# Projection of a hybrid encoder block: the ssm inputs of a token block turned by one DMA in place of TensorE transposes

## The chip, the cores and the metric

The kernel runs on the 8 cores of one Trainium2 chip. Each core takes one of the 8 sequences of the batch (4096 tokens, 1024 channels) with all weights; the cores exchange nothing. The metric is the device time of the slowest core in microseconds. It was 1876.46 us before the change (median of 3 runs, the fastest 1875.04).

## What is computed

The reference is one encoder layer. Cut to what matters here:

```python
h = rmsnorm(x, norm1_g)
q, k, v, u, g_attn, g_ssm = split(h @ w_in)           # 512, 128, 128, 512, 1024, 1024 columns
attn = windowed_gqa(rope(q), rope(k), v, sink)        # |i-j| <= 128, 8 heads, 2 kv heads
ssm = bidirectional_s5(u, ...)                        # 32 groups of 16 channels, 64 complex states each, both ways
x = x + (sigmoid(g_attn) * (attn @ w_attn_branch) + sigmoid(g_ssm) * (ssm @ w_ssm_branch)) @ w_out
x = x + (silu(h2 @ w_ffn_gate) * (h2 @ w_ffn_up)) @ w_ffn_down     # h2 = rmsnorm(x, norm2_g)
y = rmsnorm(x, norm_f_g)
```

The change concerns `u`, the 512 ssm inputs of each token. The scan does not go token by token: it takes 16 tokens as a chunk (256 chunks) and works with matrices of 16 tokens x 16 channels = 256 rows, which are two contraction steps of 128 (`kt`), one for each half chunk of 8 tokens x 16 channels.

## The kernel before, in words

Each engine has a program of its own, written out by hand and ordered by semaphores; nothing is scheduled by a tool. The stages follow each other: projection (0 to 205 us), attention together with the making of the scan's tables (to about 405), scan together with the gates (to about 695), merge (to about 955), feed-forward.

**The projection** goes over 32 tiles of 128 tokens, `for i in range(NT)` in `pe_proj`, `act_proj` and `dve_proj`. For tile i: SP loads x (L1643, four buffers, so three to four tiles ahead); ACT squares and sums it; DVE scales it (L328); TensorE turns it (L335) and DVE copies it into `hTb`, one of two buffers of 8 tiles (L340); TensorE makes q, k and v (L408, L410); DVE and ACT apply the rotation and copy; TensorE turns q and k (L421, L422), DVE and ACT copy them to `QT` (L1072) and `KT` (L809).

Eight tiles are a **block** (1024 tokens). Its ssm inputs are made while the next block's tiles run; `u_tiles(i)` gives what stands at the end of tile i. There are eight **u tiles** (blk, j): eight matmuls of 128x512 each (L436) for the tokens j, j+8, j+16, ... of the block. Even j goes to PSUM bank 6 and is copied by ACT (L816), odd j to bank 7, copied by DVE (L1079), both into `Ucm`, a single buffer [128 eight-token half chunks, 32 groups, 8 tokens, 16 channels]. A u tile waits until the copy of the one before it in the same bank is done. Then come four steps j = 8 to 11 of eight TensorE transposes each (L449): `Ucm` is turned group by group into PSUM, and ACT (L820, even j) and DVE (L1083, odd j) copy it to `X`. That copy also sorts the half chunks: even ones to kt = 0, odd ones to kt = 1, so that `X[:, kt, g, :]` is contiguous. Steps 8 and 9 of a block stand at the end of the tile with i % 8 = 7, steps 10 and 11 at the end of the next. The first copies of the next block into `Ucm` wait for the last transposes (`utr_done`). The last block's eight u tiles and four steps come after the 32 tiles, with nothing of the projection beside them.

**SP's queue** in this stage: the x loads in order of tiles; a spill of a finished `hTb` to DRAM (L1656, 2 MB) at t = 12, 20, 28 and after the loop; some constants; after the loop the move of half of `KT` to the second key buffer (L1680), which the attention stage needs: POOL clears the rows left behind by it (L1522) before TensorE may start. POOL's own queue brings two of the gate weights (L344) when the last x tile has been turned.

**Then the attention stage** starts. Beside the attention, POOL multiplies (L1537, L1538) and DVE sums (L1261, `total`) the scan's tables, TensorE turns them and SP stores them. POOL waits for `utr_done` before its first product, as one of the buffers, `pa2[1]`, lies inside `Ucm`; so does `Cb`, a table that DVE copies (L1323) before the first sum. TensorE's first attention output waits for the copies to `X`, whose banks it takes. The small `sink_split` pieces (L1102, L1105, L1188) stand between DVE's last u copies.

**The scan** reads `X` twice per group: as the moving operand of eight matmuls of 256 columns in `S(g)` (L613), and as the stationary operand of four matmuls in `O(g)` (L628).

Of the kernel before, what the change touches and what calls it, by code (L numbers as in the profile page):

```python
# [8 lines left out]
F32 = mybir.dt.float32  # L9
# [28 lines left out]
def build():  # L38
# [32 lines left out]
    with st:  # L71
# [4 lines left out]
        def sem(name):  # L76
            return st.enter_context(nc.semaphore(name))
# [67 lines left out]
        Ucm = view(R2 + 49408, [32, 8, 16])  # L145
        X = view(R3, [32, 2, 256]).rearrange("p g k c -> p k g c")
        ropet = C("rope").rearrange("p (i j) -> p i j", j=24)
# [9 lines left out]
        def u_tiles(i):  # L157
            blk, r = i // 8 - 1, i % 8
            if blk < 0:
                return []  # L160
            if r == 0:
                return [(blk - 1, 10), (blk - 1, 11)] if blk >= 1 else []
            return [(blk, j) for j in ((0, 1), (2, 3), (4,), (5,), (6,), (7,), (8, 9))[r - 1]]


        def tr_bank(i):
            return 6 if i < 8 and i % 2 else 0

        def X_bank(blk, j):
            return (6, 7, 5, 3)[j - 8] if blk == 3 else 6 + j % 2  # L170

# [26 lines left out]
        raw = [view(R4 + 24832 + i * 2048, [2, 2, 256]) for i in range(2)]  # L198
        pa2 = [view(o, [2, 16, 16], F32) for o in (R4 + 28928, R2 + 50432)]
        pb2 = [view(R4 + 30976 + i * 2048, [2, 16, 16], F32) for i in range(2)]  # L200
# [64 lines left out]
        u_done, ucm_act, ucm_dve = sem("u_done"), sem("ucm_act"), sem("ucm_dve")  # L265
        utr_done, X_dve, X_act = sem("utr_done"), sem("X_dve"), sem("X_act")

# [119 lines left out]
        def pe_proj():  # L387
# [36 lines left out]
            def u_tile(blk, j):  # L424
                hb = hTb[blk % 2]
                if j < 8:
                    m, pu = blk * 4 + j // 2, bank(6 + j % 2)
                    if j < 2:
                        if blk >= 1:
                            PE.wait_ge(X_dve if j else X_act, 2 * blk)  # L430
                    else:
                        PE.wait_ge(ucm_dve if j % 2 else ucm_act, m)
                    if blk == 0 and j == 0:
                        PE.wait_ge(wu_in, 128)
                    for k in range(8):
                        ins = PE.matmul(pu, lhsT=hb[:, k, j:1024:8], rhs=wA[:, k, 768:1280], start=k == 0, stop=k == 7)  # L436
                    ins.then_inc(u_done, 1)
                else:
                    g4, pX = j - 8, bankb(X_bank(blk, j))
                    PE.wait_ge(ucm_act, 4 * (blk + 1))  # L440
                    PE.wait_ge(ucm_dve, 4 * (blk + 1))
                    if g4 >= 2 and blk < 3:
                        PE.wait_ge(X_dve if j % 2 else X_act, 2 * blk + 1)
                    if g4 == 2 and blk == 3:
                        PE.wait_ge(QT_done, NT)
                        PE.wait_ge(KT_done, NT)
                    for gi in range(8):
                        g = g4 * 8 + gi
                        ins = PE.transpose(pX[:, gi * 128:(gi + 1) * 128], Ucm[:, g].rearrange("p s h -> p (s h)"), ident_b)  # L449
                    ins.then_inc(utr_done, 1)  # L450

# [10 lines left out]
            qk_tr(NT - 1)  # L462
            u_tile(2, 10)
            u_tile(2, 11)
            for j in range(12):
                u_tile(3, j)

        def pe_attn():
# [13 lines left out]
            def out(it):  # L482
                n, kvh = its[it]
                dl = taps(n)
                pO = bank(3 + it % 2)
                if it == 0:
                    PE.wait_ge(X_dve, 8)
                    PE.wait_ge(X_act, 8)
# [111 lines left out]
        def pe_scan():  # L600
            def S(g):
                T = tabr[g % 4]
                PE.wait_ge(tb_in[g % 4], 48 * (g // 4 + 1))
                if g == 1:
                    PE.wait_ge(th_done, 8)
                if g >= 2:
                    PE.wait_ge(mod_done, 2 * (g - 1))
                for d in range(2):
                    pS = bank(4 + 2 * (g % 2) + d)
                    for v in range(2):  # L610
                        for kt in range(2):
                            c0 = kt * 512 + d * 256 + v * 128
                            ins = PE.matmul(pS[:, v * 256:(v + 1) * 256], lhsT=T[:, c0:c0 + 128], rhs=X[:, kt, g, :],  # L613
                                            start=kt == 0, stop=kt == 1)
                ins.then_inc(S_done, 1)

            def O(g):
# [6 lines left out]
                for cb in range(2):  # L624
                    cs = slice(cb * 128, (cb + 1) * 128)
                    o = pY[:, cb * 256:(cb + 1) * 256]
                    for kt in range(2):
                        PE.matmul(o, lhsT=X[:, kt, g, cs], rhs=T[:, 2048 + kt * 256:2304 + kt * 256], start=kt == 0, stop=False)  # L628
                    for d in range(2):
# [169 lines left out]
        def act_proj():  # L799
# [11 lines left out]
            def u_tile(blk, j):  # L811
                if j < 8:
                    A.wait_ge(u_done, blk * 8 + j + 1)
                    if blk >= 1 and j == 0:
                        A.wait_ge(utr_done, 4 * blk)
                    A.copy(out=Ucm[:, :, 7 - j, :], in_=bank(6).rearrange("p (g h) -> p g h", g=32)).then_inc(ucm_act, 1)  # L816
                else:
                    g4 = j - 8
                    A.wait_ge(utr_done, 4 * blk + g4 + 1)
                    A.copy(out=X[:, :, g4 * 8:(g4 + 1) * 8, blk * 64:(blk + 1) * 64],  # L820
                           in_=bankb(X_bank(blk, j)).rearrange("p (g c k) -> p k g c", g=8, k=2)).then_inc(X_act, 1)

# [42 lines left out]
            A.activation(out=esf, in_=C("sink"), func=AF.Exp).then_inc(es_exp, 1)  # L865
            u_tile(2, 10)
            for j in range(0, 12, 2):
                u_tile(3, j)
# [178 lines left out]
        def dve_proj():  # L1047
# [26 lines left out]
            def u_tile(blk, j):  # L1074
                if j < 8:
                    DV.wait_ge(u_done, blk * 8 + j + 1)
                    if blk >= 1 and j == 1:
                        DV.wait_ge(utr_done, 4 * blk)
                    DV.tensor_copy(out=Ucm[:, :, 7 - j, :], in_=bank(7).rearrange("p (g h) -> p g h", g=32)).then_inc(ucm_dve, 1)  # L1079
                else:  # L1080
                    g4 = j - 8
                    DV.wait_ge(utr_done, 4 * blk + g4 + 1)
                    DV.tensor_copy(out=X[:, :, g4 * 8:(g4 + 1) * 8, blk * 64:(blk + 1) * 64],  # L1083
                                   in_=bankb(X_bank(blk, j)).rearrange("p (g c k) -> p k g c", g=8, k=2)).then_inc(X_dve, 1)

# [143 lines left out]
            qt(NT - 1)  # L1229
            u_tile(2, 11)  # L1230
            coefs()
            for j in range(1, 12, 2):
                u_tile(3, j)
                if 3 <= j < 8:
                    sink_split((j - 3) // 2)
# [23 lines left out]
        def dve_attn():  # L1259
# [57 lines left out]
            DV.wait_ge(u_done, 32)  # L1317
            DV.wait_ge(utr_done, 16)
# [4 lines left out]
            DV.tensor_copy(out=Cb, in_=CA)  # L1323
            for p in range(2):
                total(0, p)
            for it in range(len(its)):
                if it >= 3 and it % 2 == 1:
                    attnT_evac((it - 3) // 2)
                if it + 2 < len(its) and it % 4 == 1:
                    product((it + 2) // 4)  # L1330
                recip(it)
                if it + 2 < len(its):
# [169 lines left out]
        def pool_program():  # L1502
# [22 lines left out]
            PL.wait_ge(tab_ready, 1)  # L1525
            PL.wait_ge(utr_done, 16)
            for b in range(16):
# [110 lines left out]
        def sp_program():  # L1638
# [15 lines left out]
            def spill_h(blk):  # L1654
                SP.wait_ge(hT_done, 8 * (blk + 1))
                SP.dma_start(out=hT_d[blk], in_=hTb[blk % 2]).then_inc(hT_out[blk % 2], 16)  # L1656

            for t in range(NT):
                if t == 2:
# [14 lines left out]
                if t >= 12 and t % 8 == 4:  # L1674
                    spill_h((t - 12) // 8)
            spill_h(3)
            SP.wait_ge(KT_done, NT)
            SP.wait_ge(u_done, 24)
            SP.wait_ge(hT_out[0], 32)
            SP.dma_start(out=KZ[1][64:128, :], in_=KT[64:128, :]).then_inc(k1_in, 16)  # L1680


# [203 lines left out]
```

## Time and profile before

| what | value |
|---|---|
| median of the runs | 1876.46 us |
| the profiled execution's own time | 1877.79 us |
| its span on the slowest core, first to last instruction | 1876.7 us |
| spans of the 8 cores | 1864.7 to 1876.7 us |
| mean granted TensorE clock, core by core | 0.991 to 0.996 |

All rows come from the slowest core. Times are counted from its first instruction. PE is TensorE's matmuls and PEld its weight loads; DVE, ACT, POOL and SP are the vector, scalar, GpSimd and sync engines; SPq is SP's queue of DMA issues. Matmuls overlap: one of 512 columns is shown as 379 ns long, while the next starts some 216 ns after it.

### The profile page before, as it was taken

How to read it: one execution, taken by the hardware profiler on the slowest of the kernel's cores; microseconds unless marked ns; L12 is line 12 of the kernel's file. 1: busy time of each engine (PE TensorE's matmuls, PEld its weight loads, DVE VectorE, ACT ScalarE, POOL GpSimd, SP SyncE). 2: the span in 40 equal slices, each digit the busy share in tenths (PEclk: the TensorE clock that was granted, in tenths of full speed). 3: DMA queues.
4: the chain of work that ended last, by engine and by line, in shares of the span. 5: the costliest groups of instructions: out<-in, count | busy, mean ns of one | idle time of the engine just before them, and what ended most of it. 6: DMA issues, size and time to landing. Idle time of an engine off the chain costs nothing.

```text
span 1876.7 us, 30747 instructions; the slowest of 8 cores (1864.7 to 1876.7 us)
## 1 busy us (share of the span) xinstructions
PE 1790.7 (95%) x10120; PEld 901.6 (48%) x10120; DVE 843.6 (45%) x1415; ACT 674.8 (36%) x1252; POOL 450.4 (24%) x465
## 2 busy tenths in 40 slices
PE   6999888799999989999999999999999999999998
PEld 3666455445555544444444444444444444444443
DVE  5786588636666616565732222222322222222222
ACT  4754589767787760001012121211212112121111
POOL 2001688636455514242420000000000000000000
PEclk9999899999999999999999999999999999999999
DMA  9635333685445469999798131212303022130101
GB/s 239 189 115 127 65 117 98 166 186 169 146 148 168 134 147 279 255 245 275 217 190 160 65 92 37 93 34 79 79 34 101 23 98 60 46 104 25 75 1 56
DMA packets 128796, 231.62 MB, mean 123 GB/s; under 512 B 51976, under 2 KB 87364, under 8 KB 121924
## 3 DMA queue, kind: packets, MB, share of 16 engines
q1 hardware_dynamic: 90724, 160.94, 27.7%
q0 software_dynamic: 24768, 28.88, 10.9%
q10 hardware_dynamic: 13152, 39.85, 5.7%
q8 instruction: 87, 1.43, 0.3%
q14 instruction: 65, 0.53, 0.1%
HBM read 174.59 MB, written 76.01 MB: 134 GB/s over the span
## 4 chain that ended last, share of the span: by engine, by line
PE 85%; DMA 4%; issue 3%; DVE 2%; ACT 2%; SPq 2%; POOL 2%; DVEq 0%; ACTq 0%; POOLq 0%
PE psum L787 16%; PE psum L770 16%; PE psum L775 16%; PE psum L596 9%; PE psum L707 6%; PE psum L721 6%; PE psum L436 3%; PE psum L408 2%; PE psum L693 2%; PE psum L476 2%; PE psum L613 1%; PE psum L410 1%; DMA tabs<-arena 1%; SPq L354 1%; DMA arena<-kps 1%
## 5 line engine op out<-in xcount | busy, mean ns | idle before, releaser
L770 PE MATMUL psum<-arena 128*128 128x512 bf16 x1408 | 332.6, 379 | 1.9 <-DVE arena L1436 1.3
L775 PE MATMUL psum<-arena 128*128 128x512 bf16 x1408 | 332.6, 379 | 0.0
L1477 DVE TENSOR_TENSOR arena<-psum,arena 128x512 bf16<-128x512 f32 x176 | 121.7, 691 | 430.1 <-PE psum L775 417.6
L787 PE MATMUL psum<-arena 128*128 128x512 bf16 x1408 | 305.2, 379 | 0.0
L1029 ACT ACTIVATE arena<-psum 128x512 f32<-128x512 f32 x176 | 104.7, 596 | 434.0 <-PE psum L770 434.0
L596 PE MATMUL psum<-arena 128*128 128x512 bf16 x1024 | 232.7, 380 | 9.9 <-ACT arena L937 9.7
L770 PEld LDWEIGHTS psum<-arena 128*128 128x128 bf16 x1408 | 137.6, 98 | 168.7 <-issue 3.2
L787 PEld LDWEIGHTS psum<-arena 128*128 128x128 bf16 x1408 | 137.8, 98 | 166.1
L775 PEld LDWEIGHTS psum<-arena 128*128 128x128 bf16 x1408 | 137.8, 98 | 166.1
L1592 POOL TENSOR_SCALAR arena<-arena 128x1 f32<-128x1 f32 x64 | 12.2, 190 | 851.7 <-ACT arena L1037 516.7
L596 PEld LDWEIGHTS psum<-arena 128*128 128x128 bf16 x1024 | 99.3, 98 | 119.7 <-issue 13.6
L1037 ACT ACTIVATE arena<-arena 128x1024 bf16<-128x1024 f32 x32 | 33.8, 1057 | 291.7 <-DVE arena L1487 291.7
L1487 DVE TENSOR_TENSOR arena<-psum,arena 128x512 f32<-128x512 f32 x64 | 44.3, 692 | 169.2 <-PE psum L787 169.2
L1610 POOL TENSOR_TENSOR arena<-arena 128x512 bf16<-128x512 f32 x64 | 82.6, 1292 | 151.5 <-DVE arena L1421 151.3
L707 PE MATMUL psum<-arena 128*128 128x512 bf16 x512 | 112.5, 379 | 1.8 <-DVE arena L1411 1.8
L721 PE MATMUL psum<-arena 128*128 128x512 bf16 x512 | 112.0, 379 | 1.7 <-POOL arena L1610 1.7
L878 ACT ACTIVATE arena<-psum 128x512 bf16<-128x512 f32 x188 | 100.1, 637 | 19.0 <-PE psum L479 19.0
L1261 DVE TENSOR_TENSOR arena<-arena 128x512 bf16<-128x512 f32 (+1 forms) x80 | 88.9, 1111 | 17.9 <-DMA tabs<-arena 8.8
L1421 DVE TENSOR_TENSOR arena<-psum,arena 128x512 f32<-128x512 f32 x128 | 87.4, 690 | 21.1 <-PE psum L707 20.1
L408 PE MATMUL psum<-arena 128*128 128x512 bf16 x256 | 87.6, 387 | 7.9 <-DMA arena<-w_in 7.4
L937 ACT ACTIVATE arena<-psum 128x512 f32<-128x512 f32 x128 | 75.9, 594 | 41.4 <-PE psum L596 34.0
L1538 POOL TENSOR_TENSOR arena<-arena 128x512 f32<-128x512 f32 x64 | 87.2, 1370 | 1.8 <-DVE arena L1261 1.8
(150 smaller groups left out, 2209.0 us busy)
## 6 DMA issues: line engine op xcount, KB each, us to landing
arena<-x SPq DMA_DIRECT2D x64, 512.0 KB, 7.4
arena<-x2s SPq DMA_DIRECT2D x64, 512.0 KB, 4.4
tabs<-arena SPq DMA_DIRECT2D x16, 1024.0 KB, 4.1
arena<-tabs SPq DMA_DIRECT2D x32, 512.0 KB
sgs<-arena ACTq DMA_DIRECT2D x16, 1024.0 KB, 6.2
arena<-sgs SPq DMA_DIRECT2D x16, 1024.0 KB, 11.2
x2s<-arena ACTq DMA_DIRECT2D x32, 512.0 KB, 8.7
y<-arena SPq DMA_DIRECT2D x32, 512.0 KB, 2.6
```

The source lines that it names most:

```text
L408: PE.matmul(pq, lhsT=lhs, rhs=wA[:, k, 0:512].rearrange("p (a j d) -> p j a d", a=2, j=4), start=k == 0, stop=k == 7)
L596: ins = PE.matmul(gate_bank(q), lhsT=wgc[m // 4][:, k, (m % 4) * 128:(m % 4 + 1) * 128], rhs=hTg[n % 2][:, k, :], start=k == 0, stop=k == 7)
L707: ins = PE.matmul(bank((6, 7, 0, 1)[q % 4]), lhsT=wbr[:, ki, mo * 128:(mo + 1) * 128], rhs=src[:, ki, cs], start=ki == 0, stop=ki == 3)
L721: ins = PE.matmul(bank(4 + half), lhsT=mgT[:, k, sub * 128:(sub + 1) * 128], rhs=wout[:, k, half * 512:(half + 1) * 512], start=k == 0, st ...
L770: ins = PE.matmul(bank(mo % 2), lhsT=wfg[mo // 4][:, k, ms], rhs=hh[:, k, :], start=k == 0, stop=k == 7)
L775: ins = PE.matmul(bank(2 + mo % 2), lhsT=wfu[mo // 4][:, k, ms], rhs=hh[:, k, :], start=k == 0, stop=k == 7)
L787: ins = PE.matmul(bank(4 + half), lhsT=aT[:, mo, sub * 128:(sub + 1) * 128], rhs=wfd[mo // 4][:, mo % 4, half * 512:(half + 1) * 512], sta ...
L878: A.activation(out=Pt[it % 2][d + 1], in_=bank(q % 3), func=AF.Exp, scale=0.125).then_inc(P_done, 1)
L1029: A.activation(out=sgf[mo % 2], in_=bank(mo % 2), func=AF.Silu).then_inc(sgf_done, 1)
L1261: return DV.tensor_tensor(out=out, in0=in0, in1=in1, op=op)
L1421: DV.tensor_tensor(out=t12[q % 4], in0=bank((6, 7, 0, 1)[q % 4]), in1=sgi[n % 2][br][:, mo, :], op=ALU.mult).then_inc(t12_done, 1)
L1477: DV.tensor_tensor(out=aT[:, mo, :], in0=bank(2 + mo % 2), in1=sgf[mo % 2], op=ALU.mult).then_inc(aT_done, 1)
```

## The change

The 32 transposes of a block and the eight copies that sort it are replaced by one DMA transpose, issued by SP, which turns all of `Ucm` (128 x 4096) into `X`. `X` gets the layout [32 groups, 512 half chunks]: even and odd half chunks stay interleaved, and the scan's matmuls read every second column. The copies into `Ucm` of the next block wait for the turn to land (`X_in`) where they waited for the transposes. Steps 8 to 11 of `u_tiles` fall away. SP issues the turn of block 0, 1 at t = 22, 30, that of block 2 behind the last spill, that of block 3 behind the move of `KT`. Each waits for the one before it. `pa2[1]` moves to a buffer that the x loads no longer use, so POOL's wait falls away; the copy to `Cb`, which still lies in `Ucm`, moves into the attention loop's third round, behind a wait for the last turn.

```diff
-        X = view(R3, [32, 2, 256]).rearrange("p g k c -> p k g c")
+        X = view(R3, [32, 512])
...
             if r == 0:
-                return [(blk - 1, 10), (blk - 1, 11)] if blk >= 1 else []
-            return [(blk, j) for j in ((0, 1), (2, 3), (4,), (5,), (6,), (7,), (8, 9))[r - 1]]
+                return []
+            return [(blk, j) for j in ((0, 1), (2, 3), (4,), (5,), (6,), (7,), ())[r - 1]]
...
-        pa2 = [view(o, [2, 16, 16], F32) for o in (R4 + 28928, R2 + 50432)]
+        pa2 = [view(o, [2, 16, 16], F32) for o in (R4 + 28928, XS_OFF + 16384)]
...
+                m, pu = blk * 4 + j // 2, bank(6 + j % 2)
+                if m >= 1:
+                    PE.wait_ge(ucm_dve if j % 2 else ucm_act, m)
...
-            u_tile(2, 10)
-            u_tile(2, 11)
-            for j in range(12):
+            for j in range(8):
                 u_tile(3, j)
...
+                if g == 0:
+                    PE.wait_ge(X_in, 64)
...
-                            ins = PE.matmul(pS[:, v * 256:(v + 1) * 256], lhsT=T[:, c0:c0 + 128], rhs=X[:, kt, g, :],
+                            ins = PE.matmul(pS[:, v * 256:(v + 1) * 256], lhsT=T[:, c0:c0 + 128], rhs=X[:, g, kt::2],
...
-                        PE.matmul(o, lhsT=X[:, kt, g, cs], rhs=T[:, 2048 + kt * 256:2304 + kt * 256], start=kt == 0, stop=False)
+                        PE.matmul(o, lhsT=X[:, g, cb * 256 + kt:(cb + 1) * 256:2], rhs=T[:, 2048 + kt * 256:2304 + kt * 256], start=kt == 0, stop=False)
...
+                A.wait_ge(u_done, blk * 8 + j + 1)
+                if blk >= 1 and j == 0:
+                    A.wait_ge(X_in, 16 * blk)
+                A.copy(out=Ucm[:, :, 7 - j, :], in_=bank(6).rearrange("p (g h) -> p g h", g=32)).then_inc(ucm_act, 1)
...
+                if it == 2:
+                    DV.wait_ge(X_in, 64)
+                    DV.tensor_copy(out=Cb, in_=CA)
...
-            PL.wait_ge(utr_done, 16)
...
+            def turn_X(blk):
+                SP.wait_ge(ucm_act, 4 * (blk + 1))
+                SP.wait_ge(ucm_dve, 4 * (blk + 1))
+                if blk >= 1:
+                    SP.wait_ge(X_in, 16 * blk)
+                SP.dma_start_transpose(out=X[:, :, blk * 128:(blk + 1) * 128],
+                                       in_=Ucm.rearrange("p g s h -> p (g s h)")).then_inc(X_in, 16)
...
+                if t >= 22 and t % 8 == 6:
+                    turn_X((t - 22) // 8)
             spill_h(3)
+            turn_X(2)
             SP.wait_ge(KT_done, NT)
...
             SP.dma_start(out=KZ[1][64:128, :], in_=KT[64:128, :]).then_inc(k1_in, 16)
+            turn_X(3)
```

## Rows read from the trace of the kernel before

**Rows 1.** The page, part 1: busy us of each engine (share of the span).
```profile
PE 1790.7 (95%) x10120; PEld 901.6 (48%) x10120; DVE 843.6 (45%) x1415; ACT 674.8 (36%) x1252; POOL 450.4 (24%) x465
```

**Rows 2.** Chain of waits, 170 to 240 us: start, length, what.
```profile
185.78 16.83 PE psum L436 x64
...
203.54 1.96 PE psum L449 x32
205.65 1.05 POOL arena L1537
```

**Rows 3.** Groups by line, shapes apart: busy us, mean ns | idle before.
```profile
L436 PEld LDWEIGHTS psum<-arena 128*128 128x128 bf16 x256 | 35.5, 145 | 20.4 <-issue 5.6
...
L613 PE MATMUL psum<-arena 128*128 128x256 bf16 x256 | 34.0, 277 | 4.7 <-DMA arena<-kps 4.7
...
L628 PEld LDWEIGHTS psum<-arena 128*128 128x128 bf16 x128 | 12.5, 98 | 7.6
...
L1083 DVE COPY arena<-psum 128x1024 bf16<-128x1024 bf16 x8 | 9.7, 1219 | 1.5 <-PE psum L449 1.5
...
L449 PE MATMUL psum<-arena 128*128 128x128 bf16 x128 | 8.3, 219 | 1.4 <-DVE arena L1079 0.9 <-ACT arena L820 0.5
```

**Rows 4.** Windows: busy us of PE, PEld, DVE, ACT, POOL; granted clock, DMA share, GB/s.
```profile
94.00:101.00 7.00, 7.00 (x72) 5.08 (x70) 6.50 (x13) 5.80 (x14) 0.00 (x0) 1.00 0.66 187
137.00:146.00 9.00, 7.22 (x69) 5.07 (x69) 8.58 (x19) 5.50 (x12) 0.00 (x0) 1.00 0.89 263
186.00:192.00 6.00, 6.00 (x16) 2.42 (x15) 0.00 (x0) 0.59 (x1) 0.00 (x0) 0.54 1.18 219
```

**Rows 5.** Timeline: start, length, engine, line, what it writes and reads.
```profile
108.42 3.63 PE L436 MATMUL psum<-arena 128*128 128x512 bf16 x16
...
153.37 3.62 PE L436 MATMUL psum<-arena 128*128 128x512 bf16 x16
...
177.34 0.69 DVE L1079 CAST arena<-psum 128x512 bf16<-128x512 f32 x1 [0.55 <-PE psum L436]
...
203.67 0.61 DVE L1188 SCALAR_TENSOR_TENSOR arena<-arena 128x8 bf16<-128x8 bf16 x2
...
207.93 1.54 DVE L1261 TENSOR_TENSOR arena<-arena 128x512 bf16<-128x512 f32 x1
```

**Rows 6.** SP's queue, 95 to 96 and 140 to 142 us: issue; then us to landing.
```profile
95.27 0.33 SPq L1643 DMA_DIRECT2D arena<-x  x1
arena<-x SPq DMA_DIRECT2D x1, 512.0 KB, 5.2
...
140.81 0.33 SPq L1643 DMA_DIRECT2D arena<-x  x1
arena<-x SPq DMA_DIRECT2D x1, 512.0 KB, 11.3
```

**Rows 7.** The DMA transposes of L1774; windows beside one; packets at 984 to 992 us.
```profile
L1774 SPq DMA_TRANSPOSE arena<-arena x28: 1222/1223/1517, 976.7 to 1698.9; - x28
...
DMA to landing us min/median/max: 3.0/3.1/19.0
...
1116.50:1117.50 1.00, 1.00 (x6) 0.42 (x5) 0.69 (x1) 0.00 (x0) 0.00 (x0) 1.00 1.04 203
1118.50:1119.50 1.00, 1.00 (x7) 0.44 (x5) 0.00 (x0) 0.57 (x1) 0.00 (x0) 1.00 0.96 356
...
q0 software_dynamic: 658, 1.31, 95.5%
q1 hardware_dynamic: 654, 0.17, 15.7%
```

**Rows 8.** The spill (L1656), and the software DMA queue at 186 to 198 us.
```profile
L1656 SPq DMA_DIRECT2D hTs<-arena x4: 326/328/330, 46.0 to 174.0; - x4
...
DMA to landing us min/median/max: 10.7/12.1/14.1
...
q0 software_dynamic: 1639, 1.65, 93.7%
```

More of the change, by code:

```diff
@@ L161, in u_tiles @@
             if r == 0:
-                return [(blk - 1, 10), (blk - 1, 11)] if blk >= 1 else []
-            return [(blk, j) for j in ((0, 1), (2, 3), (4,), (5,), (6,), (7,), (8, 9))[r - 1]]
+                return []
+            return [(blk, j) for j in ((0, 1), (2, 3), (4,), (5,), (6,), (7,), ())[r - 1]]
         def tr_bank(i):
             return 6 if i < 8 and i % 2 else 0
-        def X_bank(blk, j):
-            return (6, 7, 5, 3)[j - 8] if blk == 3 else 6 + j % 2
         attnT = view(R1, [4, L])
@@ L265, in build @@
         u_done, ucm_act, ucm_dve = sem("u_done"), sem("ucm_act"), sem("ucm_dve")
-        utr_done, X_dve, X_act = sem("utr_done"), sem("X_dve"), sem("X_act")
+        X_in = sem("X_in")
         kz_set, k1_in, k0_set = sem("kz_set"), sem("k1_in"), sem("k0_set")
@@ L425, in u_tile @@
                 hb = hTb[blk % 2]
[L426 to L450, printed above, removed]
+                m, pu = blk * 4 + j // 2, bank(6 + j % 2)
+                if m >= 1:
+                    PE.wait_ge(ucm_dve if j % 2 else ucm_act, m)
+                if blk == 0 and j == 0:
+                    PE.wait_ge(wu_in, 128)
+                for k in range(8):
+                    ins = PE.matmul(pu, lhsT=hb[:, k, j:1024:8], rhs=wA[:, k, 768:1280], start=k == 0, stop=k == 7)
+                ins.then_inc(u_done, 1)
             PE.wait_ge(cb_in, 16)
@@ L486, in out @@
                 if it == 0:
-                    PE.wait_ge(X_dve, 8)
-                    PE.wait_ge(X_act, 8)
+                    PE.wait_ge(ucm_dve, 16)
+                    PE.wait_ge(ucm_act, 16)
                 PE.wait_ge(P_done, scores_through(it))
@@ L811, in u_tile @@
             def u_tile(blk, j):
[L812 to L821, printed above, removed]
+                A.wait_ge(u_done, blk * 8 + j + 1)
+                if blk >= 1 and j == 0:
+                    A.wait_ge(X_in, 16 * blk)
+                A.copy(out=Ucm[:, :, 7 - j, :], in_=bank(6).rearrange("p (g h) -> p g h", g=32)).then_inc(ucm_act, 1)
             def pre_dt():
@@ L865, in act_proj @@
             A.activation(out=esf, in_=C("sink"), func=AF.Exp).then_inc(es_exp, 1)
-            u_tile(2, 10)
-            for j in range(0, 12, 2):
+            for j in range(0, 8, 2):
                 u_tile(3, j)
@@ L1074, in u_tile @@
             def u_tile(blk, j):
[L1075 to L1084, printed above, removed]
+                DV.wait_ge(u_done, blk * 8 + j + 1)
+                if blk >= 1 and j == 1:
+                    DV.wait_ge(X_in, 16 * blk)
+                DV.tensor_copy(out=Ucm[:, :, 7 - j, :], in_=bank(7).rearrange("p (g h) -> p g h", g=32)).then_inc(ucm_dve, 1)
             lamr, lami = C("lamr"), C("lami")
@@ L1229, in dve_proj @@
             qt(NT - 1)
-            u_tile(2, 11)
             coefs()
-            for j in range(1, 12, 2):
+            for j in range(1, 8, 2):
                 u_tile(3, j)
-                if 3 <= j < 8:
+                if 3 <= j:
                     sink_split((j - 3) // 2)
@@ L1317, in dve_attn @@
             DV.wait_ge(u_done, 32)
-            DV.wait_ge(utr_done, 16)
             DV.wait_ge(qktr_done, NT)
@@ L1322, in dve_attn @@
             DV.wait_ge(tab_ready, 1)
-            DV.tensor_copy(out=Cb, in_=CA)
             for p in range(2):
```

## The prediction, made before the changed kernel had run

> **What bounds the kernel now.** I read the page first: TensorE is busy 95% of the span [rows 1], so the question is where it is not, or where work of it goes. The stretch that the change touches is the projection, which ends at 205.5 us, and the chain of waits tells what carries it: the 64 u matmuls of the last block (185.78 us, 16.83 long), then the 32 transposes of its ssm inputs (203.54), then POOL's first table product (205.65), which starts the attention stage [rows 2]. The groups by line give the prices: 128 such transposes in all, 8.3 us busy, and DVE's eight copies of 1.22 us; ACT makes eight more beside them [rows 3]. The windows show that both engines are filled where blocks 0 and 1 are turned: TensorE 7.00 of 7 us and DVE 6.50 at 94 to 101 us, then DVE 8.58 of 9 at 137 to 146, with TensorE at 7.22 [rows 4]. So the removed work is on the path. Last come SP's queue and the landings, because the new work stands there.
>
> **What it removes.** Each block loses 32 transposes. In blocks 0 to 2 they stand in two groups of 16. At 8.3 us for 128, a group is 1.0 us, so block 0, bound by TensorE, gives 2.0 us; block 1, bound by DVE, gives its two copies, 2.4 us [rows 3, 4]. Block 2's groups stand at the end, just ahead of u tile (3,0); what they give goes into a wait that is priced below, so I count nothing. Block 3: the last u matmul ends at 202.6 (185.78 + 16.83) and DVE's first table sum starts at 207.93, 5.3 later, behind the transposes, two copies and the copy to Cb [rows 2, 5]. Without them stay the last u copy (0.7) and the sink pieces, which in the old kernel run beside the transposes and end at 204.3 [rows 5], about 1.8 in all: 3.5 us given. POOL no longer waits for the turn either and has its first two products ready; the sum takes them when it starts. The copy to Cb (1 us) only moves.
>
> **What it adds: four turns on SP's queue, and who waits for them.** A turn is 1 MB. The old kernel has 28 turns of 256 KB: 1.22 us to issue, 3.1 to land when alone [rows 7]. The data of one moves at 203 GB/s; so I take 5.2 us for four times that (1.05 MB at 203 GB/s), and up to 4.9 us of issue. Behind a turn on SP wait one x load (three tiles ahead, so covered) and, at the end, the KT move. The copies of the next block wait for it: ACT at tile 0, DVE at tile 1, since Ucm is one buffer. Behind ACT's waiting copy stand the next norm square and rope copies, behind DVE's the next hT evacuation and rope products. TensorE runs on through two u tiles and the next qkv tile, whose inputs were made before, then waits at u tile 2 for ACT's copy of tile 0; it asks for the rest only behind that tile. (The moved table buffer pa2 costs nothing: it lies where no load comes any more.)
>
> On SP's queue transfers land in the order of issue: the x load issued at 95.27 lands in 5.2 us, one issued at 140.81, 2.5 us behind a 2 MB spill, takes 11.3 [rows 6]. A turn is issued right behind each of these two loads, so it lands one turn's length after them.
>
> First turn: 95.27 + 5.2 + 5.2 = 105.6; ACT's copy 0.7, so TensorE may go at 106.3. It gets to u tile (1,2) at 108.42 less 2.0, 106.4 [rows 5]. Nothing is lost, but the cover is 0.1 us: every further microsecond of landing is one of stall.
>
> Second turn: 140.81 + 11.3 + 5.2 = 157.3, copy 0.7: 158.0. TensorE is at u tile (2,2) at 153.37 less 2.4, 151.0 [rows 5]. Wait: 7.0 us. Behind such a pause the clock falls: the u matmuls that start at 185.78, after short waits around the transposes ahead of them (1.4 us for L449 alone [rows 3]), had a granted clock of 0.54 from 186 to 192 us, mostly 1.2 in place of 2.4 GHz [rows 4], which cost 6 x 0.46 = 2.8 us. I take that here too. So up to here -2.0 - 2.4 + 7.0 + 2.8 = +5.4 us.
>
> Third turn (times of the old trace; all of it then stands 5.4 later): it can't be issued before DVE's copy at 177.34 ends [rows 5], and stands behind the spill of 174.0, which lands 14.1 later [rows 8], its data some 2 us before, near 186. From 186 to 198 the software queue still moves 1639 packets of the gate weights [rows 8]. How a turn shares with it is seen at 984 to 992 us: 658 packets of the software queue against 654, one for one, although a turn's packets are 256 bytes and the others 2 KB; that turn of 256 KB took up to 19.0 us to land [rows 7]. So of the third turn's 4096 packets some 1640 move by 198, and the other 2456 need 0.6 x 5.2 = 3.1 us: landing about 202 with 0.6 to signal (an estimate). Copy 0.7: u tile (3,2) at 202.7. TensorE has done tiles 0 and 1 long before and stands idle for over 15 us. Then six u tiles, 48 matmuls: 64 take 16.83 - 2.8 = 14.0 at the full clock, so 10.5, and 2.8 for the clock again. End of the u matmuls 216.0 in place of 202.6: +13.4.
>
> The KT move stands behind the third turn and lands near 205 (0.5 MB, 2.6 us at 203 GB/s); POOL clears its rows behind it, hidden by the eleven microseconds of u matmuls still to come. The fourth turn meets a quiet queue and lands 0.9 + 1.8 + 5.2 = 7.9 us after the last u matmul; DVE asks for it in its third round of the attention stage, at the earliest four sums of 1.54 after its first [rows 5], 8.0 after that matmul. Just covered; if late, it costs the difference.
>
> **Reading with a step of two.** The 256 scan matmuls of L613 are 34.0 us busy, the 128 weight loads of L628 98 ns each; the only strided reader is the u tile's weight load, a step of 16 bytes, 145 ns against 98 [rows 3]. No row has a step of 4 bytes. Ends: nothing (a gain is excluded, the columns are as many), or 48% on both, 16.3 + 6.0 = 22.3 us. I take 0, as 4 bytes lie nearer to the contiguous row. The Trainium skill (Advanced Engine Details and Errata, section SBUF Cachelines) says that reads keep full speed while two or more fall in one 16-byte line; by that rule a step of 4 bytes is free, and the 145 ns at 16 bytes agree with it.
>
> **Sum.** +5.4 + 13.4 - 3.5 = +15.3 us. The profiled execution took 1877.79 (span 1876.7), so 1893.1 for it; the median of the runs is 1.3 lower, so 1891.8.
>
> **Rivals.**
> A, hidden: the turns land before anyone asks. It decides at the third: issued at 178.1, it must land before TensorE comes to u tile (3,2), near 186 (the old (3,0) starts at 185.78; ahead of it two groups of transposes with their waits go, and two u tiles of 1.75 come in). For it: alone a turn would take 1.8 + 5.2 = 7 us. Against: the spill in front of it and the weights beside it. Then the blocks give 2.0 + 2.4 + 2.4 and the end 3.5: 1876.5 - 10.3 = 1866. 10%.
> B, the step costs: at 48% the forecast becomes 1891.8 + 22.3 = 1914. Against: 4 bytes is not 16. 8%.
> C, the turn moves as fast as ordinary copies, which ran at 356 GB/s right behind one [rows 7]: 2.9 us in place of 5.2, so the second wait is 2.3 shorter and the last 2456 packets 1.3: 1888. The 203 GB/s speak against it. 6%. The Trainium skill (Advanced Engine Details and Errata, section X-Bar Transpose (TRN2)) states just this, transposes as fast as regular DMAs with 350 to 400 GB/s expected; this trace has 203.
> The forecast: 76%. Its own range is 1880 to 1904: the second wait may be 3 shorter, the clock may hold at one place (2.8) and the third turn land 4 earlier; or the packets of the weights slow down by the turn's (4), the first turn be 3 late and a part of the step's price be due.
>
> **Chances.** The range that holds 8 in 10 is 1875 to 1908: it leaves out most of A and of B. A measurement of this kernel tells a change of about 2%, 37.5 us, from none. Faster by that: 1%. Slower by that needs B at its upper end: 4%. Within: 95%.
>
> **What would show it.** Right: TensorE idle by over 10 us ahead of u tile (3,2), after 16 of the last block's 64 u matmuls, released by ACT's copy, which waits for a landing near 200 us; a wait of 4 to 9 us near 150; granted clock about 0.5 behind both; L613 and L628 as long as before; the stages after the projection as long as before, only later. Wrong: third turn's landing below 190, or a step between scan matmuls above the old one.

## The result, and the profile after

The changed kernel took 1894.86 us, the median of ten executions (1884.77 to 2142.4); the kernel before, beside it, 1875.75. The ratio is 1.0082, with a 95% interval of 1.0059 to 1.0105; it is not the quotient of these two medians, as it leaves out the executions in which the cores of a die ran at a lower clock, and the medians of the others are 1890.41 and 1875.04 us. So the change costs some 15.4 us (1890.41 - 1875.04). The interval lies clear of 1, but the loss is below the 2% from which a kernel counts as slower here. Forecast were 1891.8 us. A second comparison, below, gave 1.0091.

The profiled execution took 1884.77 us, the shortest of its kernel. Its slowest core is core 3 (span 1883.7), but the rows below are those of core 7 (span 1877.7), the core whose rows stand ahead of the prediction. On all eight cores the third turn takes 22.0 to 23.4 us, as the rows show it for this one.

SP's queue of the changed kernel, by its timeline (start, length, what), at the four turns (L1629). L1609 are x loads, L1622 the spills, L1657 the KT move:

```profile
95.04 0.33 SPq L1609 DMA_DIRECT2D arena<-x  x1
95.53 5.86 SPq L1629 DMA_TRANSPOSE arena<-arena  x1
...
139.44 12.17 SPq L1629 DMA_TRANSPOSE arena<-arena  x1
151.71 0.51 SPq L1609 DMA_DIRECT2D arena<-x  x1
175.15 0.33 SPq L1622 DMA_DIRECT2D hTs<-arena  x1
179.28 20.49 SPq L1629 DMA_TRANSPOSE arena<-arena  x1
199.97 0.56 SPq L1657 DMA_DIRECT2D arena<-arena  x1
217.23 4.94 SPq L1629 DMA_TRANSPOSE arena<-arena  x1
```

The second column is what to see. An x load or a spill holds the queue for a third of a microsecond; a turn held it for 4.94 us when nothing else moved and for 20.49 us when much did. Whatever comes next on SP starts only then.

The chain of waits of the same core (start, length, what), from the second turn to the first table sums:

```profile
139.44 14.23 DMA arena<-arena
153.75 0.59 ACT arena L795
154.47 3.65 PE psum L429 x16
...
179.28 22.74 DMA arena<-arena
202.10 0.59 ACT arena L795
202.83 13.49 PE psum L429 x48
218.25 0.70 DVE arena L1227
```

It is read downwards: the third turn (22.74 us to its landing), ScalarE's first copy of block 3, then the 48 u matmuls of tiles 2 to 7. Before, the block's 64 u matmuls stood there in one piece [rows 2]. What TensorE waited for between 130 and 220 us, by the waits (total, times, longest):

```profile
PE psum L429 <- ACT arena L795: 18.2, 2, 15.9
PE psum L332 <- DVE arena L337: 2.7, 1, 2.7
```

15.9 us is the wait for the third turn; the other of the two, for the second turn, is 2.3. The granted clock is the seventh figure group of the windows (after the busy times of PE, PEld, DVE, ACT, POOL), then DMA share and GB/s:

```profile
137.00:146.00 9.00, 9.00 (x62) 5.75 (x63) 6.54 (x16) 4.49 (x12) 0.00 (x0) 0.81 1.00 305
138.00:140.00 2.00, 2.00 (x8) 0.96 (x7) 1.89 (x2) 1.50 (x4) 0.00 (x0) 0.50 1.03 443
150.00:156.00 6.00, 3.74 (x24) 2.42 (x23) 2.24 (x4) 1.84 (x4) 0.00 (x0) 1.00 1.01 236
186.00:202.00 16.00, 0.93 (x5) 0.34 (x3) 0.00 (x0) 0.00 (x0) 0.00 (x0) 0.68 1.20 177
203.00:209.00 6.00, 6.00 (x15) 2.28 (x15) 0.00 (x0) 0.59 (x1) 4.01 (x2) 0.52 0.11 22
```

In 186 to 202 us TensorE works 0.93 of 16 us, and for the 6 us behind that it runs at 0.52 of full speed, mostly 1.2 in place of 2.4 GHz; before, the first 6 us of the block's u matmuls had 0.54 [rows 4]. At 138 to 140 us, where the clock is 0.50 above, the same core had 1.00 in the kernel before:

```profile
138.00:140.00 2.00, 1.24 (x13) 0.97 (x14) 1.79 (x8) 0.83 (x3) 0.00 (x0) 1.00 0.73 258
```

The scan's groups, shapes apart (busy us, mean ns | idle before), answer to those of [rows 3]:

```profile
L593 PE MATMUL psum<-arena 128*128 128x256 bf16 x256 | 34.1, 275 | 0.0
...
L608 PE MATMUL psum<-arena 128*128 128x256 bf16 x128 | 24.4, 273 | 0.0
L608 PEld LDWEIGHTS psum<-arena 128*128 128x128 bf16 x128 | 12.5, 98 | 7.7
```

With a step of two the matmuls take 275 ns (277 before), the loads 98 (98): the reads cost nothing here.

### The profile page after: what moved, and what is told of

Read it like the earlier page. It is cut to its first block, busy times and chain, and to the rows that moved or that the text cites. A ratio compares the mean times of both kernels' runs of the same rounds, so it can differ in the third digit from the quotient of the medians.

```text
span 1883.7 us, 30434 instructions; the slowest of 8 cores (1877.0 to 1883.7 us)
## 1 busy us (share of the span) xinstructions
PE 1785.4 (95%) x9992; PEld 894.8 (48%) x9992; DVE 835.3 (44%) x1407; ACT 667.7 (35%) x1244; POOL 451.2 (24%) x465
## 4 chain that ended last, share of the span: by engine, by line
PE 83%; DMA 7%; issue 3%; DVE 3%; ACT 2%; POOL 2%; SPq 1%; DVEq 0%; ACTq 0%; POOLq 0%
PE psum L767 16%; PE psum L750 15%; PE psum L755 15%; PE psum L574 9%; PE psum L701 6%; PE psum L687 6%; PE psum L429 2%; PE psum L405 2%; DMA arena<-arena 2%; PE psum L454 2%; PE psum L673 1%; DMA tabs<-arena 1%; PE psum L593 1%; DMA arena<-x2s 1%; PE psum L407 1%
## 5 line engine op out<-in xcount | busy, mean ns | idle before, releaser
L1558 POOL TENSOR_SCALAR arena<-arena 128x1 f32<-128x1 f32 x64 | 12.2, 190 | 852.6 <-ACT arena L1010 516.7
```

## The experiments

Three theories stood against each other. Theory 1: the turns are held by what shares the DMA engines with them and by what stands ahead of them on SP's queue, and since the u columns have one buffer, that lands on TensorE. Theory 2: a turn of 1 MB is slow in itself. Theory 3: the loss lies in the scan's stepped reads. Every kernel ran beside the kernel before, and the ratios are to it. In the table, "3rd turn" is the time from issue to landing, "last u" the end of the last u matmul, "scores start" the start of the first score matmul of the attention stage, "store" the start of the first table store; all four are medians over the eight cores of the profiled execution, in us.

| kernel | ratio (95% interval) | 3rd turn | last u | scores start | store |
|---|---|---|---|---|---|
| before | 1 | - | 202.2 | 205.0 | 225.2 |
| changed | 1.0082 (1.0059 to 1.0105) | 22.7 | 216.6 | 218.8 | 233.6 |
| changed, again | 1.0091 (1.0067 to 1.0115) | 23.0 | 219.8 | 221.9 | 237.1 |
| weights later | 0.9992 (0.9979 to 1.0004) | 8.0 | 200.8 | 204.1 | 218.8 |
| turns ahead of spills | 1.0001 (0.9988 to 1.0013) | 16.4 | 207.8 | 210.8 | 226.1 |
| both | 0.9974 (0.9958 to 0.9991) | 6.7 | 194.8 | 199.2 | 215.2 |
| both, again | 0.9982 (0.9967 to 0.9998) | 6.7 | 195.6 | 198.9 | 215.9 |
| block 2 by TensorE | 1.0002 (0.9982 to 1.0022) | - | 205.6 | 207.8 | 222.9 |
| step of one | 1.0065 (1.0043 to 1.0087) | 23.7 | 220.4 | 222.6 | 237.8 |
| second buffer | 1.0066 (1.0042 to 1.0090) | 24.1 | 203.1 | 216.3 | 236.1 |
| second buffer, KT first | 0.9998 (0.9980 to 1.0015) | 18.8 | 201.8 | 206.2 | 220.9 |
| both, weights last | 0.9967 (0.9954 to 0.9981) | 6.7 | 194.2 | 198.2 | 213.4 |
| the same, KT first | 0.9968 (0.9946 to 0.9990) | 6.7 | 195.7 | 197.8 | 211.4 |
| POOL waits | 1.0096 (1.0074 to 1.0118) | 24.0 | 219.6 | 223.2 | 239.5 |

**The changed kernel again**, no edit.

> The changed kernel once more, unaltered, as the yardstick for the runs beside it. Every theory expects what the first comparison gave: a ratio of 1.006 to 1.011 to the kernel before (some 1882 to 1896 us), the third turn 22 to 24 us from issue to landing, TensorE's wait for it 16 to 17 us, and the last u matmul at 214 to 218 us in the profile.

The ratio, 1.0091, and the third turn came as expected; the last u matmul came later, at 219.8 (212.0 to 222.9 by core). From one profiled execution to another, and from core to core, the third landing moves by up to eleven microseconds (198.7 to 209.4 here, 200.9 to 205.6 in the first), and the end of the projection with it; in the kernel before, the projection's last u matmul ended between 199.0 and 203.2.

**The weights later.** POOL's software queue:

```
-            PL.wait_ge(xtr_done, NT)
+            PL.wait_ge(X_in, 48)
             for c in range(2):
                 load_w(...)
```

> The two gate weight loads of POOL's queue are issued when the third turn has landed, instead of after the last h transpose; nothing else changes. Theory 1 (the turns are held by what shares the DMA engines with them and stands ahead of them: the weight packets one for one, and the spill of block 3 ahead in SP's queue): the spill and the third turn together have 2 MB + 1 MB to move without the weights beside them, so the third turn lands at 190 to 195 us instead of 202 to 203, the last u matmul at 204 to 209 us, and the time falls by 6 to 10 us, to a ratio of 1.002 to 1.005. Theory 2 (a turn of 1 MB takes some 23 us in itself): it lands where it did, and the ratio stays 1.006 to 1.011. Theory 3 (the loss is in the scan's stepped reads): no change either.

More than expected: the third turn, on core 6, was issued at 185.21 and landed 8.44 us later, by the chain of waits:

```profile
185.21 8.44 DMA arena<-arena
193.73 0.59 ACT arena L795
194.46 10.57 PE psum L429 x48
```

The spill ahead of it took 8.3 us to land where it had taken 13.0 in the changed kernel (core 7) and 14.1 in the one before [rows 8]. Behind the shorter wait the 48 u matmuls take 10.57 us, and not the 13.49 that they took at half the clock. The last u matmul comes 16 to 19 us earlier than in the changed kernel, and the loss is gone. Theories 2 and 3 fall as the cause: neither the turn nor the step was touched.

**The turns ahead of the spills**, weights as in the changed kernel:

```
+                if t == 12:
+                    spill_h(0)
                 if t >= 22 and t % 8 == 6:
                     turn_X((t - 22) // 8)
+                if t >= 22 and t % 8 == 7:
+                    spill_h((t - 15) // 8)
...
-            spill_h(3)
             turn_X(2)
+            spill_h(3)
```

> Each turn is put ahead of the neighbouring spill in SP's queue (second turn ahead of the spill of block 1, third ahead of the spill of block 3); the gate weights stay where they were. Theory 1: the third turn then has only the weight packets beside it, one for one, so it takes about twice the 6.7 us that the fourth turn took alone: it is issued at 172 to 180 us and lands at 186 to 194; the last u matmul at 202 to 208 us; ratio 0.996 to 1.003. Theory 2: the third turn still takes some 22 us, landing no earlier than 195, ratio 1.004 to 1.011. Theory 3: ratio 1.006 to 1.011.

The ratio fits theory 1. The second turn falls from 14.3 to 9.0 us and its wait is gone (6.8 us from u tile (2,0) to (2,2), as in the kernel before). The third, with nothing but the weights beside it, takes 16.4 us: 2.4 times the 6.7 that the fourth takes alone, not twice. It lands at 194.3 (median), just past the late end of what was expected. On the slowest core (core 1), by the chain of waits:

```profile
177.59 17.17 DMA arena<-arena
```

**Both edits together.**

> Both of the two edits beside it: turns ahead of the spills, and the gate weights issued only once the third turn has landed. Theory 1: every turn lands 6 to 9 us after its issue, TensorE's waits for u copies behind a turn fall from 16.6 us to under 3, the last u matmul comes at 200 to 204 us as in the kernel before, and the time is below the kernel before because the transposes and their evacuations are gone: ratio 0.993 to 0.998 (1863 to 1872 us). Theory 2: the third turn still lands about 20 us after its issue, ratio 1.004 or more. Theory 3 (stepped reads cost in the scan): u ends early, but the ratio stays above 1.000.

The third turn takes 6.7 us, no u copy waits for a turn long enough to be seen on TensorE, and the kernel is faster than the one before. Of the third turn's 22.7 us in the changed kernel, then, 6.7 are its own, 1.3 come from the spill ahead of it alone (8.0), 9.7 from the weights alone (16.4) and the remaining 5 from both at once; that the weights slow the spill too (13.0 to land, 8.3 without them) fits that. The ratio is at the weak end of what was expected, because three things are still late. On the slowest core (core 1) the chain of waits shows two of them, the move of KT behind the spill (182.96) and then POOL's clear (L1489):

```profile
177.19 4.96 SPq L1629
182.25 0.52 SPq L1622
182.96 9.76 DMA arena<-arena
192.88 3.52 POOL arena L1489
```

The third is the fourth turn: beside the weights it takes 16.1 us on this core (15.4 in the median), and VectorE waits 3.66 us for it at the copy to Cb.

A part of the gain is the clock, which the prediction did not count: the 64 u matmuls of the last block now take 14.0 to 14.1 us on every core, as at 2.4 GHz, where they took 13.8 to 16.9 in the kernel before (16.83 on core 7, with 0.54 in their first 6 us [rows 2, 4]). The transposes and the short waits just ahead of them are gone.

**Block 2 by TensorE**, the other blocks by DMA (the transposes and copies of the kernel before, put into the interleaved X, for one block; they and their waits are not printed here):

```
-            return [(blk, j) for j in (..., (7,), ())[r - 1]]
+            return [(blk, j) for j in (..., (7,), (8, 9) if blk == 2 else ())[r - 1]]
...
             spill_h(3)
-            turn_X(2)
```

> Block 2 alone is turned as in the kernel before (TensorE transposes, copies by ScalarE and VectorE, here into the interleaved X); blocks 0, 1 and 3 by DMA. This prices the third turn by itself. Theory 1 (the loss is the wait of block 3's u copies for the third turn, with its engines idle): that wait, 16 to 20 us, is gone, TensorE's transposes and their copies come back at 2 to 4 us; the last u matmul at 199 to 205 us, ratio 0.997 to 1.001. Rival (the loss is spread over all four turns or lies in the scan): the ratio falls by no more than a quarter, to 1.006 or above.

1.0002 is within theory 1's range; the last u matmul, at 205.6, comes just after the 199 to 205 expected. Without the third turn the loss is gone: what the three other turns cost and what they give cancel within the measurement. Against the changed kernel it is 0.0089 of 1880 us, some 17 us.

**A step of one:**

```
-  rhs=X[:, g, kt::2]
+  rhs=X[:, g, kt * 256:(kt + 1) * 256]
-  lhsT=X[:, g, cb * 256 + kt:(cb + 1) * 256:2]
+  lhsT=X[:, g, cb * 256 + kt * 128:cb * 256 + kt * 128 + 128]
```

> The scan's matmuls read 256 (or 128) neighbouring columns of X in place of every second one, so the columns that they read are other ones and the output is not the reference's; counts, shapes and banks are unchanged. Theory 1: the step costs nothing, the scan's matmuls stay at 34 and 272 to 277 ns and its weight loads at 98 ns, ratio 1.006 to 1.011 as for the changed kernel. Theory 3 (stepped reads cost): the scan becomes shorter by up to the 22 us that were its upper bound, ratio 0.998 to 1.004.

```profile
L593 PE MATMUL psum<-arena 128*128 128x256 bf16 x256 | 34.0, 277 | 2.2 <-DMA arena<-kps 2.1
...
L608 PE MATMUL psum<-arena 128*128 128x256 bf16 x128 | 24.4, 273 | 0.0
L608 PEld LDWEIGHTS psum<-arena 128*128 128x128 bf16 x128 | 12.5, 98 | 7.6
```

By the groups of its slowest core (core 6), reading neighbours is as long as reading every second column. The intervals of the ratios (1.0065 and 1.0091) overlap, and the rows decide: nothing that can be seen is paid for the step. The rule of the Trainium skill that the prediction named (Advanced Engine Details and Errata, section SBUF Cachelines) agrees with these rows.

**A second buffer** for block 3's u columns, in the half of the h tile that block 2 has left (VectorE's copies and the turn use it in the same way):

```
+        Ub = [Ucm, Ucm, Ucm, view(R1 + 8192, [32, 8, 16])]
...
+                if blk == 3 and j == 0:
+                    A.wait_ge(hT_out[0], 32)
-                if blk >= 1 and j == 0:
+                elif blk >= 1 and j == 0:
                     A.wait_ge(X_in, 16 * blk)
```

> Block 3's u copies go to another buffer (half of the h tile that block 2 has left), so they wait for no turn; the turns, the spills and the weights stay where they are, and the third turn stays as slow as it is. Theory 1 (it is the one buffer, not the turn's own length, that costs): the last u matmul at 197 to 202 us although the third turn still lands at 200 to 208; but the move of KT behind that turn in SP's queue still lands at some 205, POOL's clear of the score operand follows it, and the scores start at 207 to 212 instead of 202 to 206 before; ratio 1.000 to 1.004. Rival (slow turns cost through the DMA traffic itself, whoever waits): ratio 1.005 or more.

The last u matmul is back at 203.1 and TensorE waits for no third turn; yet the ratio stays at 1.0066, the rival's number. The reason is not the rival's, though. SP's queue on the slowest core (core 5):

```profile
185.17 23.43 SPq L1634 DMA_TRANSPOSE arena<-arena  x1
208.80 0.56 SPq L1662 DMA_DIRECT2D arena<-arena  x1
```

and its waits from 180 to 225 us:

```profile
PE psum L455 <- POOL arena L1494: 14.7, 1, 14.7
```

The KT move could not even be issued before 208.80, POOL's clear (3.51 us) comes behind its landing and TensorE stands 14.7 us for it, where the rows of the changed kernel had 15.9 for the copies. The wait was not removed but handed to the next in line. Theory 1 had the path right and the size wrong: it expected scores at 207 to 212, and they start at 216.3.

**The same with the KT move ahead of the third turn** (the two lines exchanged):

> As the run beside it, and the move of KT is put ahead of the third turn in SP's queue. Theory 1: nothing on the way to the scores waits for a turn any more; the scores start at 200 to 205 us, the third and fourth turns land by 225, before VectorE's third division needs them, and the kernel beats the one before: ratio 0.995 to 0.999. Rival (the queue order does not matter, the scores wait for something else): ratio as in the run beside it, within 0.002.

The scores start 10 us earlier and the ratio falls by 0.0068: the order of the queue was the cause, and the rivals of both runs fall. That the kernel did not beat the one before is a miss. Third and fourth turn now stand together on the queue, the fourth lands at 216.8, and VectorE waits for it at the copy to Cb (by the timeline of the slowest core, core 1, the wait in brackets):

```profile
217.78 0.43 DVE L1302 CAST arena<-arena 128x512 bf16<-128x512 f32 x1 [3.22 <-DMA arena<-arena]
```

The scan stage was also longer in this profile (271.0 us from its first L594 matmul to its last L612 matmul, the median over the cores, against 263 to 265 in the kernel before and in all other runs but one), with 8.2 us of waits for its table loads on core 1. The one other run is the last with the KT move put ahead, below (269.4); whether that comes from the edit stays open.

**Both edits, with the weights behind POOL's first four products.**

```
-            PL.wait_ge(X_in, 48)
-            for c in range(2):
-                load_w(...)
...
             for b in range(16):
+                if b == 1:
+                    PL.wait_ge(X_in, 64)
+                    for c in range(2):
+                        load_w(...)
```

> As the run with turns ahead of the spills and the weights behind the third turn, with the weights put later still, behind POOL's first four products (and so behind all four turns). Theory 1: the fourth turn, which took 16.1 us beside the weight packets there, takes 6 to 8 us again; the spill of block 3 and the move of KT land 2 to 4 us earlier, so the scores start at 192 to 198 us on most cores; VectorE's wait of 3.5 us for the fourth turn is gone; ratio 0.993 to 0.997, the best of all. Rival (what is left of those waits is covered by the scores): ratio within 0.0015 of the run that it is built on.

Every turn from the third on takes 6.7 us, VectorE's wait is gone, the scores start at 195.5 to 199.8, on half of the cores later than expected. No version was faster: 0.9967, 6.2 us less than the kernel before and over 1.1% less than the changed one. Against the run beside it (0.9982) the gain is 0.0015 and the intervals overlap, so how much of it is due to the last move is not settled. One reason why it is so little can be read from the timelines. Without the last move VectorE waited 3.1 to 3.8 us at the copy to Cb, and the copy then took 0.43 us on every core, while POOL stood idle; now it does not wait, but the same copy runs beside POOL's products and takes 2.97 us.

**The same with the KT move ahead of the spill of block 3** (the two lines exchanged):

> As the best run so far (turns ahead of the spills, the weights behind all turns), with the move of KT put ahead of the spill of block 3 too, so that only the third turn stands in front of it. Theory 1 (SP's queue lands in the order of issue, and the chain behind the third turn is spill, KT move, POOL's clear of 3.5 us, POOL's products): the move lands at 185 to 188 us instead of 190 to 192, the scores follow the last u matmul by some 2 us instead of 3.7, and the first table store comes 2 to 4 us earlier; ratio 0.994 to 0.997. Rival (VectorE's first sum, which must also wait for the spill of block 3, is then the late one): first store no earlier, ratio 0.996 to 0.999.

The scores follow the last u matmul by 2.1 us, and the first store comes 2 us earlier; but the second store is 14.4 us behind it in place of 12.5, and the ratio does not move (0.9968, which lies in the ranges of both theories). So neither theory is borne out whole: the two microseconds were won and given back within one store. The scan stage, too, is longer in this profile, as it was in the other run with the KT move ahead. The chain of waits has POOL's products there, with an issue of the weight loads (0.90 us) among them; that these are the cause was not tried.

**POOL waits** for the last u copies before its first product, as it did before for the last transposes:

```
             PL.wait_ge(tab_ready, 1)
+            PL.wait_ge(ucm_dve, 16)
+            PL.wait_ge(ucm_act, 16)
             for b in range(16):
```

> The changed kernel, with POOL made to wait before its first product for the last u copies, nearly as the kernel before did (its wait for the last transposes is what the change took away). It prices the step that the prediction left out: the products that POOL has ready when VectorE's first sum comes. If these are worth what the traces suggest, the first table store comes 20 to 24 us behind the last u matmul instead of 16 to 18, and the time rises by 2 to 6 us over the changed kernel, to a ratio of 1.009 to 1.012; if they are worth nothing, the store stays at 16 to 18 us behind and the ratio at 1.006 to 1.010.

The first store comes 19.6 us behind the last u matmul in place of 17.0 and 17.5: POOL's lead is worth 2.1 to 2.6 us there, a little less than expected. The time shows no difference (1.0096 against 1.0091).

## Why the prediction was right, and where not

The total was right: 1890.4 us, for 1891.8 forecast. The main term, the wait for the third turn, and the reason for it were right too. Three terms were not: block 1 did not give its 2.4 us (the forecast was too fast there), the second turn's wait was far too long, and POOL's ready products were left out (too slow there). Step by step, by core 7 of the profiles before and after:

- **First turn: right.** It lands at 103.27 (forecast 105.6), u tile (1,2) starts at 106.5 (forecast 106.4): block 0 gave 1.9 of its 2.0 us.
- **Block 1's 2.4 us: not given.** At u tile (2,0) TensorE is 1.3 us ahead of the old kernel, not 4.4. It comes earlier to a place where VectorE is the later one (2.7 us of waiting for L337, behind 2.35 us of table work), and behind that pause the clock is 0.50 from 138 to 140 us; before, the wait at this place was 1.7 us and the clock kept 1.00. This wait stood in neither the sum nor the rivals.
- **Second turn: the term that was mis-sized.** Forecast were a wait of 7.0 and a clock loss of 2.8, in all +5.4 up to here; measured are a wait of 2.3, a granted clock of 1.00 behind it, and +1.1 at u tile (2,2). Two of the signs that the prediction named, a wait of 4 to 9 us near 150 and half the clock behind it, did not come on this core. The x load ahead of the turn came as forecast (issued at 138.90 and 11.2 us to its landing, 150.1; before 152.1, less block 0's 2.0). But the turn landed 3.6 us behind it, at 153.67, and not one turn's length of 5.2 (the first turn, 3.9 behind its load); and TensorE was ready 3.2 later than forecast, since block 1 had given nothing. The second profile of the changed kernel has some +3.6 at this u tile (median over the cores). The wait was 1.9 to 3.1 us on all cores, but the clock loss did come on some: by the windows, behind this wait the clock fell to about 0.50 on cores 0, 2, 5 and 6, and in the second profile on 0, 1, 2, 3 and 5.
- **Third turn: right.** Issued 4.1 us behind the spill, it lands 26.9 us behind it (forecast 28 from the spill's 174.0); the copy and the tiles follow as forecast: u tile (3,2) 0.8 behind the landing, 48 matmuls in 13.49 (forecast 13.3, with the clock). The last u matmul is 13.7 later than before, 12.6 of it here (forecast 13.4 here, and 18.8 with what stood ahead). The runs on weights and order bear out both of its causes, and the packets of the two queues at 188 to 192 us of the changed kernel (DMA view: packets, MB, share of time) show the sharing, 618 of the weights to 619 of the turn:

```profile
q0 software_dynamic: 618, 0.62, 93.3%
q1 hardware_dynamic: 619, 0.16, 29.7%
```

- **End of the projection: right, but not whole.** VectorE's first sum starts 1.9 us behind the last u matmul (forecast 1.8, before 5.3). POOL's two ready products, which the prediction did not count, give another 2.1 to 2.6 by the run in which POOL waits: the first store follows after 16.9 us, not 23.1. So the end gives 6.1, for 3.5 forecast.
- **Fourth turn: right.** It lands 7.6 us behind the last u matmul, and the copy to Cb waits for nothing.
- **The step of two: right**, by rows and by a run. Rival B falls.
- **Rival C** falls: a turn with nothing beside it still needs 6.7 us for its 1 MB. **Rival A** falls for the kernel as it was changed, and is close to what it becomes with other neighbours: with both edits and the weights put last TensorE waits for no turn from the third on, and the ratio of 0.9967 (1870 us) comes within 4 us of A's 1866, though some 2.5 us of its gain come from the clock, which A did not count.

Added up for core 7 these terms come to +7.6 us at the first store (225.7 to 233.2), half of the 15.3 forecast; those of the second profile come to 11.9 (median over the cores). The stages behind were as long as before, as the prediction had it: in the medians over the cores the first store is 8.4 us later, the scan's start 8.5, its end 7.7 and the last instruction 7.1. The two profiled executions agree with that, 1884.77 against 1877.79, 7.0 us. The medians lie further apart because the changed kernel's profiled execution was its shortest, 5.6 below its median of 1890.41, and the old kernel's was 2.8 above its 1875.04. What the longer executions lose is in no profile. But the sixteen cores of the two profiles of the changed kernel show what can vary: where the clock fell behind the second turn's wait, the third turn lands at 204.9 to 209.4 us (one core: 201.5), elsewhere at 198.7 to 203.3, and the first store is later than on the same core of the kernel before by 6.7 to 15.7 us (median 11.8), elsewhere by 3.8 to 8.1 (7.3). The slowest core sets the time, so an execution with more such cores would be longer; that this is the rest of the 15.4 is argued, not shown. So the close hit of the total is partly luck: the path, the wait and their reason were right, but the terms as the profiles have them add up to 7.6 and 11.9, and not to 15.3.

## What to carry to other kernels

A transfer that replaces engine work takes its price from its neighbours: look at what stands ahead of it on its queue, what moves on the other queues at that time, and who waits on its source buffer. Here the same four transfers came with a loss of 15 us or a gain of 6, and the difference was two waits and the order of a few lines. A second buffer alone does not help while the slow transfer still blocks the queue: the wait passes to whatever is issued next.

## What was not expected of the hardware

A DMA transpose of 1 MB held the issuing queue for 4.9 us when alone, 12.2 and 20.5 beside other traffic, and 23.4 in the run with the second buffer; the plain spill of 2 MB held the same queue for 0.33. On core 7 of the changed kernel the queue came free 1.8 to 2.3 us ahead of each turn's landing, so most of the data had to move first. The prediction had taken the 256 KB transposes' 1.22 us [rows 7] four times, and no more.

Alone, such a transpose moved at 200 to 230 GB/s (by the DMA view of the run with both edits, slices of 0.2 us, the third turn from 178.2 on; the figures 1081 and 330 belong to the transfers behind it):

```profile
GB/s 0 0 0 0 0 0 0 0 0 0 0 4 165 232 211 210 202 212 229 214 215 220 215 216 225 215 215 220 218 212 224 215 216 223 214 200 1081 330 0 0
```

The Trainium skill (Advanced Engine Details and Errata, section X-Bar Transpose (TRN2)) expects 350 to 400 GB/s; measured were 203 in the kernel before [rows 7] and the rates above, and here the measurement decides. Beside the weight loads of the software queue it took 16.4 us in place of 6.7.

And the clock: on core 7, behind a pause of 2.7 us that ended at 136.94, TensorE was granted 0.50 from 138 to 140 us (1.2 GHz), and behind one of 2.3 us that ended at 154.47 it kept 1.00. On core 2 of the same execution it was the other way round: 1.00 behind a pause of 2.6 us, and 0.50 from 152 to 154 us behind one of 2.9. Over all cores the clock fell on seven of eight behind the first pause, 2.6 to 2.7 us long on each, and behind the second, 1.9 to 3.1 us, on four. The forecast of 2.8 us for every such wait was too simple; a pause of 2.6 or 2.7 us was followed by either clock, so something besides its length decides, and no run shows what.

A copy on VectorE was slowed beside POOL's products: the copy to Cb, 128x512 from 32 to 16 bits, took 0.43 us in the run with both edits, where POOL stood idle, and 2.97 us where POOL multiplied all the while. That POOL is the reason is read from these two runs, not tried by itself.
